# Second head's rows loaded one stage early, weight tiles queued behind heads, two norms with tokens on partitions, first attention scores issued in the projections

## The chip, the cores and the metric

The kernel runs on one core of a Trainium2 chip. The metric is the time of one execution in microseconds; the kernel before takes 2970.73 us (median of three runs, 2969.41 to 2974.12). Engines are named as in the profile: PE is TensorE (PEld its weight loads), DVE is VectorE, ACT is ScalarE, POOL is GpSimd, SP issues nearly all DMAs.

## The reference

Two blocks on 512 tokens of width 2048. The first norms the input and projects it to an S5 recurrence with a gated unit, four heads of differential attention and four heads of attention to 256 memory tokens, each with a gate; their outputs go through `w_out`, are normed and added. The second block has two layers over the 512 tokens and 256 context tokens, and a last norm. Cut to what this change touches:

```python
def rmsnorm(x, g):                       # mean over the 2048 features of a token
    var = jnp.mean(x32 * x32, axis=-1, keepdims=True)
    return x32 * lax.rsqrt(var + 1e-6) * g

# first block
q = apply_rope(q_d, cos, sin)            # four heads, each a pair of 64 channels
k = apply_rope(k_d, cos, sin)
y_d = diff_attention(q, k, v, lam, ...) * silu(g_d)
x = x + rmsnorm(mix @ w_out, norm_post)  # the "first norm" below

# second block, per layer
q, k, v, up, uf, g = split_proj(h @ w_in[l])
s = einsum(q, k) * 128 ** -0.5           # 8 heads, 2 groups of keys
...
return rmsnorm_2(x, final_norm_g)        # the "final norm" below
```

## The kernel before

Activations lie with features on partitions and tokens along the row: a chunk of 128 features by 512 tokens is one operand, and 16 chunks make a row of tokens. Every large product is split into a high and a low part, so each weight tile (1 MB, 128 outputs by 2048 inputs) is first copied to a rounded high part by ScalarE, and then VectorE (or GpSimd) subtracts it to give the low part; TensorE does three products per chunk. `raw` has four slots for weight tiles as they come from DRAM, `w_hi` and `w_lo` two each.

The program is a row of blocks, one per stage. Within a block each engine has its own stream, written by hand, and the streams wait for one another by counting semaphores; at the end of a block all engines meet at a barrier. Nothing reorders a stream, DMAs neither: SP issues them in program order, and a wait in its stream holds back all that stands behind it. `wait_ge(s.h, s.at(n))` waits until the n-th event of this use of the semaphore; the bases are advanced on the host at the end of each function.

The stages that the change touches, in order:

`glu` (line 1228), the gated units. TensorE multiplies the glu weights; VectorE and ScalarE gate. Near its end the first differential head is prepared: `load_first` (1223) has loaded its queries, keys and values to `FIRST_Q`, `FIRST_K`, `FIRST_V`; VectorE multiplies them by the sine table (line 1345) and then the cosine table (1347), each adding one to `q_done`, TensorE rotates (1372) and VectorE adds (1325). SP's stream ends with the stores of the two Fourier matrices (1254) and the wait for them.

`middle_attention` (1613), four differential and four memory heads, each of four units of 128 queries. TensorE per unit: the scores two units on (1705, with the mask added by 1709), the turned weights of this unit (1734), the rows of the last (1744). At the first unit of a head it also rotates the next head's queries and keys (1721); the operands come from GpSimd, which multiplies by cosine (1808) and sine (1810), four products a head, and then does the head's gate (1814, 1816). VectorE adds the rotated parts (1937), takes the maximum (1944), and combines a unit's two softmaxes (1963). SP first issues four gate rows, then three tiles of `w_out` (1667), then per head the next queries (1671) after its first rotation, the next keys (1673) after the second, and the next values (1675). The tiles are first read by ScalarE at unit 24 of 32.

`projections` (2187), once per layer. It begins with norms over the features. TensorE sums the squares over the partitions by a product with a matrix of ones (`sum_of`), so that the sum stands in every partition; ScalarE first converts weight tile 1 (2414) and then takes the root of 512 columns (2416); VectorE takes the reciprocal of 512 columns (2505). In layer 0 VectorE then scales the 16 chunks (2510), GpSimd adds the block's input to each (2695) after it has made the low part of weight tile 1 (2688), ScalarE squares each for the next norm (2424), TensorE sums the squares (2743) and multiplies the context tokens (`context`). In layer 1 the one norm leads straight to the projections. The stage ends with the 36 weight tiles; while they run, SP has already loaded the attention's first queries, keys and values (2363).

`layer_attention` (1390), once per layer, eight heads of six units (layer 1: four). TensorE starts with `scores(0)`, `scores(1)`, `values(0)` (lines 1487 to 1489; scores are line 1455). SP's stream starts:

```python
sp.dma_start(g_sb[0], proj2[28])     # 1436, gate of head 0
sp.dma_start(mix_sb, mixd[0])        # 1438
for n in range(1, 4):
    sp.dma_start(raw[:, n, :], then(n))   # 1442, three weight tiles
sp.dma_start(q_sb[1], proj2[1])      # 1425, queries of head 1
sp.dma_start(k_sb[1], proj2[9])      # 1427
```

`final_norm` (2864) is a block of its own: sum (2868, 2869), root (2874), reciprocal of 512 columns (2880), 16 scalings (2884), and four stores of 1 MB, each after four scalings.

## Time and profile before

| | |
|---|---|
| runs shown, median | 2970.73 us |
| profiled execution | 2971.86 us |
| its span, first to last instruction | 2970.1 us |
| granted TensorE clock, mean | 0.981 |
| busy: PE, PEld, DVE, ACT, POOL | 95%, 75%, 51%, 33%, 16% |
| DMA | 447 MB, 151 GB/s over the span |

The profile comes from one execution. Its page gives the busy time of each engine, the span in 40 slices, the chain of work that ended last, and the costliest groups of instructions. The granted clock is in shares of full speed; TensorE runs at one of two levels, 2.4 GHz (1.0) and 1.2 GHz (0.5), and a value between is a mean over a stretch. Beside the page, the trace answers for a stretch of time: the timeline in order of time, busy time and clock by windows, waits by releaser, and DMA issues with the time to landing. A PE entry is one pass: a product of full-precision operands shows as two entries, one of rounded operands as one. A line number is a line of the kernel before. Times of the timeline count from the start of the span.

### The profile page before, as it was taken

The numbers are of one execution on the slowest core, as the hardware profiler recorded it, in microseconds if no ns is written. First come the engines' busy times: TensorE is split into PE (matmuls) and PEld (weight loads), VectorE is DVE, ScalarE is ACT, GpSimd is POOL, SyncE is SP. The second block draws the span as 40 slices with busy tenths as digits, with TensorE's granted clock in tenths as the row PEclk, the third lists the DMA queues.
The fourth block names the chain that finished last, engine by engine and source line by source line (L and its number), as shares of the span: only waits on it lengthen the run. The fifth ranks groups of instructions, "written<-read, shape, count | busy, mean of one in ns | idle before, by whom it ended". The sixth has DMA issues, their size and how long they took to land. (4 is left out here: it accounts for less than half of the span.)

```text
span 2970.1 us, 36237 instructions
## 1 busy us (share of the span) xinstructions
PE 2818.9 (95%) x14018; PEld 2224.1 (75%) x14018; DVE 1514.0 (51%) x2062; ACT 990.7 (33%) x1717; POOL 488.0 (16%) x597
## 2 busy tenths in 40 slices
PE   7899999999779989999999999999989999989997
PEld 5666666668458868888888877788878877867785
DVE  6587778777663551135523436322253385546334
ACT  4444444445353342112212126311142222226321
POOL 2454444423331040000000002100010000002000
PEclk9999999999889999999999999999999999999998
DMA  5577777774232242233333342322313444441421
GB/s 184 193 293 302 299 277 310 297 291 171 101 102 93 99 156 90 92 130 121 120 105 117 123 156 67 115 92 84 124 46 108 151 165 149 150 171 61 163 100 56
DMA packets 111687, 447.20 MB, mean 151 GB/s; under 512 B 11440, under 2 KB 19760, under 8 KB 76208
## 3 DMA queue, kind: packets, MB, share of 16 engines
q1 hardware_dynamic: 111536, 445.16, 41.2%
q8 instruction: 98, 1.61, 0.2%
q14 instruction: 53, 0.43, 0.0%
HBM read 375.25 MB, written 69.86 MB: 150 GB/s over the span
## 5 line engine op out<-in xcount | busy, mean ns | idle before, releaser
L2780 PE MATMUL ps<-h_hi,w_hi 128*128 128x512 f32 x1600 | 576.9, 361 | 0.0
L2781 PE MATMUL ps<-h_lo,w_hi 128*128 128x512 f32 x1600 | 565.2, 353 | 0.0
L2782 PE MATMUL ps<-h_hi,w_lo 128*128 128x512 f32 x1600 | 561.4, 351 | 0.0
L398 PE MATMUL ps<-h_hi,w_hi 128*128 128x512 f32 (+1 forms) x1152 | 412.0, 358 | 12.1 <-PEq L1418 4.6
L399 PE MATMUL ps<-h_lo,w_hi 128*128 128x512 f32 (+1 forms) x1152 | 411.8, 357 | 0.0
L400 PE MATMUL ps<-h_hi,w_lo 128*128 128x512 f32 (+1 forms) x1152 | 409.8, 356 | 0.0
L2780 PEld LDWEIGHTS ps<-h_hi,w_hi 128*128 128x128 f32 x1600 | 301.9, 189 | 49.8 <-issue 6.2
L2781 PEld LDWEIGHTS ps<-h_lo,w_hi 128*128 128x128 f32 x1600 | 301.6, 189 | 46.6 <-issue 6.2
L2782 PEld LDWEIGHTS ps<-h_hi,w_lo 128*128 128x128 f32 x1600 | 300.7, 188 | 43.6
L2556 DVE TENSOR_TENSOR w_lo<-raw,w_hi 128x2048 fp32r<-128x2048 f32 x64 | 146.4, 2288 | 312.0 <-ACT w_hi L2456 311.9
L398 PEld LDWEIGHTS ps<-h_hi,w_hi 128*128 128x128 f32 x1152 | 219.5, 190 | 46.3 <-issue 10.8
L400 PEld LDWEIGHTS ps<-h_hi,w_lo 128*128 128x128 f32 x1152 | 218.9, 190 | 31.8
L399 PEld LDWEIGHTS ps<-h_lo,w_hi 128*128 128x128 f32 x1152 | 219.4, 190 | 30.5
L2409 ACT ACTIVATE xw<-ps 128x512 f32<-128x512 f32 x88 | 42.1, 517 | 593.5 <-PE ps L2782 552.9
L1505 POOL TENSOR_TENSOR h_lo<-xw,h_hi 128x768 fp32r<-128x768 f32 (+1 forms) x16 | 25.4, 1588 | 1234.8 <-ACT h_hi L1553 1234.8
L1121 PE MATMUL ps<-h_hi,w_hi 128*128 128x512 f32 x512 | 203.9, 398 | 15.4 <-DVE w_lo L1028 8.0
L1123 PE MATMUL ps<-h_hi,w_lo 128*128 128x512 f32 x512 | 200.6, 392 | 0.0
L1122 PE MATMUL ps<-h_lo,w_hi 128*128 128x512 f32 x512 | 200.4, 391 | 0.0
L2131 ACT ACTIVATE wide<-xw 128x512 f32<-128x512 f32 (+3 forms) x48 | 33.8, 703 | 480.2 <-DVE stat L2155 417.3
L2147 DVE SCALAR_TENSOR_TENSOR xw<-ps,mods,xw 128x512 f32 (+3 forms) x48 | 31.8, 662 | 255.4 <-PE ps L400 223.5
L357 DVE TENSOR_TENSOR w_lo<-raw,w_hi 128x2048 fp32r<-128x2048 f32 x52 | 119.8, 2304 | 75.3 <-ACT w_hi L323 75.3
L1121 PEld LDWEIGHTS ps<-h_hi,w_hi 128*128 128x128 f32 x512 | 96.7, 189 | 58.6 <-DVE w_lo L1028 21.7
(394 smaller groups left out, 4716.5 us busy)
## 6 DMA issues: line engine op xcount, KB each, us to landing
raw<-w_in SPq DMA_DIRECT2D x112, 1024.0 KB, 5.2
raw<-ada_w SPq DMA_DIRECT2D x96, 1024.0 KB, 8.6
raw<-w_out SPq DMA_DIRECT2D x48, 1024.0 KB, 5.0
proj<-xw SPq DMA_DIRECT2D x60, 384.0 KB, 2.5
xw<-proj SPq DMA_DIRECT2D x72, 256.0 KB, 3.8
xw<-proj SPq DMA_DIRECT2D x46, 384.0 KB, 3.4
xw<-resid SPq DMA_DIRECT2D x8, 1536.0 KB, 12.3
proj<-wide SPq DMA_DIRECT2D x32, 256.0 KB, 11.0
```

The costliest lines, as they stand in the source:

```text
L357: dve.tensor_tensor(w_lo[:, j % 2, 0:size], raw[:, j, 0:size], w_hi[:, j % 2, 0:size].bitcast(F32), ALU.subtract).then_inc(lo_done.h, 1)
L398: pe.matmul(a_[q], wh, h_hi[:, h0 + k, lo:hi], start=k == 0, stop=False)
L399: pe.matmul(a_[q], wh, h_lo[:, h0 + k, lo:hi], start=False, stop=False)
L400: ins = pe.matmul(a_[q], wl, h_hi[:, h0 + k, lo:hi], start=False, stop=k == nk - 1)
L1121: pe.matmul(acc, wh, h_hi[:, k, 0:T], start=k == 0, stop=False)
L1122: pe.matmul(acc, wh, h_lo[:, k, 0:T], start=False, stop=False)
L1123: ins = pe.matmul(acc, wl, h_hi[:, k, 0:T], start=False, stop=k == KC - 1)
L2409: act.activation(stage[par][:, a:b], a_, ACT.Copy)
L2556: dve.tensor_tensor(w_lo[:, j % 2, :], raw[:, j, :], w_hi[:, j % 2, :].bitcast(F32), ALU.subtract).then_inc(lo_done.h, 1)
L2780: pe.matmul(a_[q], wh, h_hi[:, k, a:b], start=k == 0, stop=False)
L2781: pe.matmul(a_[q], wh, h_lo[:, k, a:b], start=False, stop=False)
L2782: ins = pe.matmul(a_[q], wl, h_hi[:, k, a:b], start=False, stop=k == KC - 1)
```

## The change

Five edits; the semaphore bases of the new counts are advanced with the others.

1. SP loads the second head's queries and keys at the end of `glu`, after the third and fourth event of `q_done`, and `middle_attention` no longer does so.
2. The tiles 0 to 2 of `w_out` are issued one by one behind the values of heads 1, 2 and 3, instead of all ahead of head 1's rows.
3. In layer 0's first norm the products are turned round: each 128 tokens' squares are the stationary operand and one column of ones the moving one, so that the sums stand with tokens on partitions, in 4 columns of one bank. Root and reciprocal take these 4 columns. TensorE then spreads the reciprocals back over all partitions by four products with the identity. For both layers ScalarE's root now stands ahead of the conversion of weight tile 1.
4. `final_norm` does the same; the factor is read from PSUM.
5. `scores(0)` of both `layer_attention` stages moves to the end of TensorE's stream in `projections`.

```diff
@@ glu, SP
                     sp.wait_ge(four_st.h, four_st.at(32))
+                    for q, (dst, r) in enumerate(((FIRST_Q, 17), (FIRST_K, 21))):
+                        sp.wait_ge(q_done.h, q_done.at(3 + q))
+                        sp.dma_start(dst, proj[r]).then_inc(loaded[q].h, 16)
@@ layer_attention, PE
-                    scores(0)
                     scores(1)
                     values(0)
@@ middle_attention, SP
-                    for n in range(3):
-                        sp.dma_start(raw[:, n, :], then(n)).then_inc(raw_full[n].h, 16)
                     for i in range(1, 2 * H):
                         if i < H:
-                            sp.wait_ge(rot_done.h, rot_done.at(2 * i - 1))
-                            sp.dma_start(q_sb, proj[16 + i]).then_inc(loaded[0].h, 16)
-                            sp.wait_ge(rot_done.h, rot_done.at(2 * i))
-                            sp.dma_start(k_sb, proj[20 + i]).then_inc(loaded[1].h, 16)
+                            if i > 1:
+                                sp.wait_ge(rot_done.h, rot_done.at(2 * i - 1))
+                                sp.dma_start(q_sb, proj[16 + i]).then_inc(loaded[0].h, 16)
+                                sp.wait_ge(rot_done.h, rot_done.at(2 * i))
+                                sp.dma_start(k_sb, proj[20 + i]).then_inc(loaded[1].h, 16)
                             sp.wait_ge(m3.h, m3.at(i))
                             sp.dma_start(v_t[0], proj[24 + i]).then_inc(loaded[2].h, 16)
+                            sp.dma_start(raw[:, i - 1, :], then(i - 1)).then_inc(raw_full[i - 1].h, 16)
@@ projections, with roots, invs = stat[:, 0:TB], stat[:, 8:8 + TB]; ACT
+                    act.wait_ge(sum_ready.h, sum_ready.at(1))
+                    if l:
+                        act.activation(rms, bank(4), ACT.Sqrt, bias=lam[:, 7:8], scale=1.0 / D).then_inc(rms_ready.h, 1)
+                    else:
+                        act.activation(roots, bank(4)[:, 0:TB], ACT.Sqrt, bias=lam[:, 7:8], scale=1.0 / D).then_inc(rms_ready.h, 1)
                     act.wait_ge(raw_full[1].h, raw_full[1].at(16))
                     act.activation(w_hi[:, 1, :], raw[:, 1, :], ACT.Copy).then_inc(hi_done.h, 1)
-                    act.wait_ge(sum_ready.h, sum_ready.at(1))
-                    act.activation(rms, bank(4), ACT.Sqrt, bias=lam[:, 7:8], scale=1.0 / D).then_inc(rms_ready.h, 1)
@@ DVE
                     dve.wait_ge(rms_ready.h, rms_ready.at(1))
-                    dve.reciprocal(bank(5), rms).then_inc(st.step(), 1)
-                    dve.wait_ge(st.sem, st.now)
+                    if l:
+                        dve.reciprocal(bank(5), rms).then_inc(st.step(), 1)
+                        dve.wait_ge(st.sem, st.now)
+                    else:
+                        dve.reciprocal(invs, roots).then_inc(inv_ready.h, 1)
+                        dve.wait_ge(spread.h, spread.at(1))
@@ PE
-                    sum_of(bank(4), 0, T)
                     if l:
+                        sum_of(bank(4), 0, T)
                         sum_of(sums_c, T, W)
                     else:
+                        for q in range(TB):
+                            pe.matmul(bank(4)[:, q:q + 1], acc_sq[:, q * P:(q + 1) * P], ones[:, 0:1], start=True, stop=False)
+                            ins = pe.matmul(bank(4)[:, q:q + 1], tmp[:, q * P:(q + 1) * P], ones[:, 0:1], start=False, stop=True)
+                        ins.then_inc(sum_ready.h, 1)
+                        pe.wait_ge(inv_ready.h, inv_ready.at(1))
+                        for q in range(TB):
+                            ins = pe.matmul(bank(5)[:, q * P:(q + 1) * P], invs[:, q:q + 1].to_broadcast([P, P]), ident[:],
+                                            start=True, stop=True)
+                        ins.then_inc(spread.h, 1)
                         for k in range(KC):
                             context(0, k)
@@ end of PE's stream
+                    pe.wait_ge(loaded[0].h, loaded[0].at(16))
+                    pe.wait_ge(loaded[2].h, loaded[2].at(16))
+                    pe.wait_ge(staged.h, staged.at(IN2 - 1))
+                    for a, b in both:
+                        ins = pe.matmul(psum[0][:, a:b], q_next[:, 0:P], k_next[:, a:b], start=True, stop=True)
+                    ins.then_inc(s_ready.h, 1)
@@ final_norm, the same sums and spreading in PE (banks 0 and 1), root of 4 columns in ACT; DVE
-                    dve.reciprocal(rstd[:, 0:T], tmp[:, 0:T]).then_inc(st.step(), 1)
-                    dve.wait_ge(st.sem, st.now)
+                    dve.reciprocal(invs, roots).then_inc(inv_ready.h, 1)
+                    dve.wait_ge(spread.h, spread.at(1))
                     for k in range(KC):
                         x = xk[:, k, 0:T]
-                        dve.scalar_tensor_tensor(x, x, col("final", k), rstd[:, 0:T], ALU.mult, ALU.mult).then_inc(m1.h, 1)
+                        dve.scalar_tensor_tensor(x, factor, col("final", k), x, ALU.mult, ALU.mult).then_inc(m1.h, 1)
```

## Rows read from the trace of the kernel before

**Rows 1.** The timeline around the first rotation: start, duration, engine, line, shapes [idle before]

```profile
763.56 1.22 PE L1709 MATMUL ps<-wide,ident_sb 128*128 128x128 f32 x4
...
769.36 0.35 DVE L1963 SCALAR_TENSOR_TENSOR xw<-xw,wide 128x128 f32<-128x128 f32 x1
...
770.32 0.27 PE L1734 MATMUL ps<-ident_sb,xw 128*128 128x128 f32 x1
...
771.74 0.29 DVE L1973 COPY xw<-ps 128x128 f32<-128x128 f32 x1
...
777.43 1.26 POOL L1808 TENSOR_TENSOR xw<-xw,wide 128x512 f32<-128x512 f32 x1 [27.98 <-DMA xw<-proj]
...
780.18 2.05 PE L1721 MATMUL ps<-xw,rot_sb 128*128 128x512 f32 x2 [9.58 <-POOL xw L1810]
...
785.01 2.08 PE L1705 MATMUL ps<-xw 64*128 64x512 f32 x4
...
785.73 0.16 DVE L1958 RECIPROCAL wide<-wide 128x2 f32<-128x2 f32 x1
```

**Rows 2.** DMA view, issues: all, and from 766.1 to 766.5; us to landing

```profile
xw<-proj SPq DMA_DIRECT2D x72, 256.0 KB, 3.8
...
xw<-proj SPq DMA_DIRECT2D x1, 256.0 KB, 11.2
```

**Rows 3.** The timelines of ScalarE, GpSimd and VectorE, first norm of layer 0

```profile
1058.06 1.91 ACT L2414 ACTIVATE w_hi<-raw 128x2048 fp32r<-128x2048 f32 x1 [0.28 <-PEq L257]
...
1060.04 4.62 POOL L2688 TENSOR_TENSOR w_lo<-raw,w_hi 128x2048 fp32r<-128x2048 f32 x1 [118.46 <-ACT w_hi L2414]
...
1065.09 19.74 POOL L2695 TENSOR_TENSOR xw<-xw,raw 128x512 f32<-128x512 f32 x16 [0.42 <-DVE xw L2510]
...
1064.19 10.63 DVE L2510 SCALAR_TENSOR_TENSOR xw<-ps,cv,xw 128x512 f32<-128x512 f32 x16
```

**Rows 4.** The timeline, start of layer 0's attention

```profile
1754.37 5.46 PE L1455 MATMUL ps<-xw 128*128 128x512 f32 x8 [3.04 <-PEq L2267]
...
1756.51 0.48 SPq L1425 DMA_DIRECT2D wide<-proj  x1
...
1762.88 0.85 PE L1472 MATMUL ps<-ident_sb,xw 128*128 128x128 f32 x6 [1.69 <-DVE xw L1585]
...
1770.97 1.46 PE L1455 MATMUL ps<-xw,wide 128*128 128x512 f32 x4
```

**Rows 5.** Issues of the DMA view from 1756.4 to 1756.9

```profile
wide<-proj SPq DMA_DIRECT2D x1, 384.0 KB, 12.3
```

**Rows 6.** The timeline of TensorE, start of layer 1's attention

```profile
2665.00 2.93 PE L1455 MATMUL ps<-xw,wide 128*128 128x512 f32 x4 [4.07 <-DMA wide<-proj]
```

**Rows 7.** The chain that ended last: start us, us, what

```profile
2948.31 1.10 PE ps L2868 x2
...
2951.02 3.36 DVE wide L2880
```

**Rows 8.** The timeline, end of the gated stage

```profile
758.07 1.28 DVE L1347 TENSOR_TENSOR xw<-xw,wide 128x512 f32<-128x512 f32 x2
```

**Rows 9.** The timeline, second and third head

```profile
799.29 1.13 PE L1721 MATMUL ps<-xw,rot_sb 128*128 128x512 f32 x2 [1.21 <-DVE xw L1937]
...
801.40 1.27 POOL L1810 TENSOR_TENSOR xw<-xw,wide 128x512 f32<-128x512 f32 x1
...
801.51 1.58 DVE L1963 SCALAR_TENSOR_TENSOR xw<-xw,wide 128x384 f32<-128x384 f32 x1
...
816.62 0.62 DVE L1963 SCALAR_TENSOR_TENSOR xw<-xw,wide 128x384 f32<-128x384 f32 x1
```

**Rows 10.** The same timelines, first norm of layer 1

```profile
2172.96 0.69 ACT L2416 ACTIVATE wide<-ps,lam_sb 128x512 f32<-128x512 f32 x1 [0.26 <-PE ps L2734]
...
2179.99 1.28 POOL L2699 TENSOR_TENSOR h_lo<-xw,h_hi 128x512 fp32r<-128x512 f32 x1 [4.01 <-ACT h_hi L2433]
```

**Rows 11.** Windows view: us, busy PE, PEld, DVE, ACT, POOL, clock, DMA, GB/s

```profile
790.00:880.00 90.00, 65.72 (x340) 45.32 (x341) 66.38 (x185) 49.39 (x164) 34.70 (x39) 0.92 0.19 59
```

More of the change, by code:

```diff
@@ L2867, in _ @@
                 def _(pe):
-                    pe.matmul(bank(0), ones[:], acc_sq[:, 0:T], start=True, stop=False)
-                    pe.matmul(bank(0), ones[:], tmp[:, 0:T], start=False, stop=True).then_inc(m3.h, 1)
+                    for q in range(TB):
+                        pe.matmul(bank(0)[:, q:q + 1], acc_sq[:, q * P:(q + 1) * P], ones[:, 0:1], start=True, stop=False)
+                        ins = pe.matmul(bank(0)[:, q:q + 1], tmp[:, q * P:(q + 1) * P], ones[:, 0:1], start=False, stop=True)
+                    ins.then_inc(m3.h, 1)
+                    pe.wait_ge(inv_ready.h, inv_ready.at(1))
+                    for q in range(TB):
+                        ins = pe.matmul(factor[:, q * P:(q + 1) * P], invs[:, q:q + 1].to_broadcast([P, P]), ident[:], start=True, stop=True)
+                    ins.then_inc(spread.h, 1)
                 @block.scalar
```

8 lines of the change are left out of this document (5 added, 3 removed).

## The prediction

> **What bounds the kernel now.** I read the page first (TensorE is busy in nearly every slice, and the chain that ended last holds only the last 10 us), so a change pays only where TensorE, or the end of the program, stands still. Then I read the timeline around each edit. Everywhere else the stages hand over at barriers, so a microsecond won inside a stage moves all later stages by a microsecond.
>
> Start of the differential heads: TensorE finishes turning unit 0's weights at 770.32 + 0.27 and then idles 9.58 us until 780.18, where it rotates the second head's queries [rows 1]. The releaser is GpSimd, which starts its four multiplications at 777.43, at once when the queries land. These 256 KB took 11.2 us [rows 2], as three 1 MB weight loads lie ahead of them in SP's queue; GpSimd minus 11.2 gives the issue, 766.2.
>
> First norm of the first layer: ScalarE converts weight tile 1 (1058.06, 1.91 us), then takes the root when TensorE's sums are there. GpSimd subtracts tile 1's low part (1060.04, 4.62 us, so to 1064.66) and at 1065.09 begins 16 additions that run without a gap for 19.74 us [rows 3]. Each addition also needs VectorE's scaled row, but GpSimd is the pacemaker: VectorE's 16 rows take 10.63 us against 19.74.
>
> Start of the two attention stages: in layer 0 TensorE runs eight products in 5.46 us at the low clock; four of them are `scores(0)`. The next head's first product stands at 1770.97, and its queries were issued at 1756.51 and took 12.3 us, so they are there at 1768.8 [rows 4, 5]. In layer 1 the same product waits 4.07 us for its DMA, to 2665.00 [rows 6].
>
> End: sums at 2948.31, reciprocal over 512 columns from 2951.02 for 3.36 us, so scaling begins at 2954.4, 6.1 us after the sums began [rows 7]. Scaling and the four stores behind it are unchanged.
>
> **Part A, second head's rows and the weights' place.** The two loads are now issued in the gated stage when the cosine products have read the buffers. These two are 1.28 us from 758.07 [rows 8], so the loads go out at about 758.8 and 759.4, with nothing ahead of them, and with the 3.8 us that 256 KB take in the middle [rows 2] they are there about when the head stage starts, near 763, where they cost nothing or a few tenths. SP waits there for VectorE products that end before the stage does; only the stage's end is queued behind it, and that waits for VectorE anyway. GpSimd starts at 763.0 instead of 777.43: four multiplications, then two for the first gate, six by 1.26 us and a little between them, to 770.8.
>
> This has a price. The combination L1963 over 384 columns takes 0.62 us with GpSimd idle (816.62), and 1.58 us when it meets a GpSimd product (801.40 to 802.67) [rows 9]: it finishes about 0.4 us after GpSimd. Unit 0's combination, at 769.36, now meets GpSimd's last gate product, to 770.8, and ends near 771.1 instead of 769.7 [rows 1]. Its transposes follow to 771.5, then the first rotation. VectorE meanwhile does unit 1's combination and unit 2's maximum; before, this ended with a copy at 771.74 + 0.28 [rows 1]. 1.3 us later is 773.3, then the rope addition, 0.7, so the second rotation starts at 774.0. It needs 1.13 us less a little [rows 9] and the scores follow at 775.0, where 785.01 stood [rows 1]: **10.0 us gained**. Without the collision it would be 773.7, 11.3 us gained; with one more collision of 1.3 us, 8.7. Low end taken: 8.5.
>
> The Trainium skill ("SBUF — State Buffer", section "SBUF: two separate sides") says a VectorE instruction with two SBUF inputs and a GpSimd one exclude each other for a whole instruction. By that rule alone the loser could wait a full 1.3 us at each of the two combinations that GpSimd's six products span; the trace agrees with the blocking (1.58 against 0.62), and the sum would be the 8.7 just given.
>
> Weights: tiles 0 to 2 now follow each head's values in SP's queue. Tile 0 goes out before unit 0's transposes, so before 770.3, and the next queries after the first rotation, near 772.6; alone in the queue 1 MB is mostly through by then. The tile is first read at unit 24 of 32. Priced at nothing; if a head's queries did fall behind a tile, a head would lose up to 5 us, and three heads 15.
>
> **Part B, first norm.** For the sums, two products of 512 columns (four instructions) become eight of one column (16 instructions, each with its own weight load). No row has such a width. The nearest are the transposes with the same load: six in 0.85 us at the high clock, 0.14 each [rows 4], and four in 1.22, 0.30 each, at the low one [rows 1]. Start-to-start the first is 0.11 us, so 16 take 1.8 us with the last one's latency, against some 2.0 now (two of the four instructions took 1.10 [rows 7]). Bounds: 0.05 each, 1.0 us, to 0.30 each, 4.9 us.
>
> The Trainium skill ("TensorE: Matmul & The Clock Gate", section "LDWEIGHTS") puts a load of 128 columns at 128/1.2, so 107 ns whatever streams behind it. By that price 16 pairs would take 1.7 us plus latency, the same sum; no row here shows the single column.
>
> Root and reciprocal shrink to 4 columns. The reciprocal of 2 columns is 0.16 us [rows 1] against 3.36; for the root, between 0.16 and the 0.69 of 512 columns [rows 10], I take 0.3. Eight products of 128 columns then spread the factors: 1.1 us, low clock 2.4. VectorE's scaling thus starts near 1061.8, 2.4 us early. **But nothing waits for it.** ScalarE's tile conversion now stands behind the root: it starts at 1058.08 + 1.8 + 0.35 = 1060.2 instead of 1058.06. GpSimd's subtraction follows at 1062.2 and ends at 1066.8, and the 16 additions begin there, at 1066.85 against 1065.09: **1.8 us lost**; bounds 0.9 to 4.9 with the sums' bounds. The context products that queue behind the spreading on TensorE end near 1068, just before the first square.
>
> In layer 1 only ScalarE's order changes. The root is where it was (2172.96 to 2173.65 [rows 10]), the conversion and subtraction end at 2173.65 + 1.91 + 0.07 + 4.5 = 2180.1, where GpSimd's next work starts at 2179.99 after 4.01 us of idling: 0.1 us once, absorbed by later idling. Nothing.
>
> **Part C, first scores.** Four of the eight products move ahead of the barrier, where TensorE has nothing to do while ScalarE and VectorE empty the last tile; at the high clock half of their 2.7, so 1.4 us, of the 3.04 that it idled there [rows 4]. That frees half of 5.46, 2.7 us or more, at the front. In layer 0 this is capped by the query load: 1770.97 becomes 1768.9, **2.1 us gained**, and all that follows is TensorE's own stream. In layer 1 the load already ends last, at 2665.0, and starts at the same moment of the stage as before: nothing. Bounds 0 to 2.2, as a landing has no reason to come sooner.
>
> **Part D, final norm.** New chain: 1.8 (sums) + 0.3 + 0.16 + 1.1 (spreading) + 0.1 for one more handover = 3.5 us against 6.1: **2.6 us gained**. Bounds: 4.9 + 0.7 + 0.2 + 2.4 + 0.1 = 8.3, so 2.2 lost, to 1.0 + 0.3 + 0.16 + 1.1 + 0.1 = 2.7, so 3.4 gained. The scaling reads its factor from PSUM now, as the first norm's rows do at 0.66 us each [rows 3], the pace of 1 MB of output in 2.7 us; taken at nothing, and 16 times a tenth at worst.
>
> **Sum.** 10.0 - 1.8 + 2.1 + 2.6 = 12.9 us. The profiled execution took 2971.86 (span 2970.10), so 2958.9 by its own time. It lies 1.13 above the median 2970.73 of the runs shown, so the median after should be 2957.8.
>
> **Rivals.**
> 1. *Part A is eaten by a new late transfer or by GpSimd.* If each of the three heads finds its queries behind a weight tile, or VectorE is blocked at more units, A is worth about 5 and the total 8: 2963. For it: 11.2 us for 256 KB behind weights. Against: each tile goes out while SP still waits for the next rotation.
> 2. *The narrow products are dear.* At 0.30 each B loses 4.9 and D loses 2.2: 10.0 - 4.9 + 2.1 - 2.2 = 5.0, so 2966. For it: no row shows them, and TensorE has just stood idle. Against: in the final norm the wide sums still ran at the high clock (1.10 us for two [rows 7]; by 5.46 us for four such and four half as wide [rows 4] the low one needs about 1.8).
> 3. *The change does not do what it says.* If GpSimd still starts near 777, A is 0 and 2.9 remain: 2968. Against: at 777.43 only the load was late.
> 4. *Slower: the clock.* From 790 to 880 the stage has 65.7 us of TensorE work at a mean clock of 0.92 [rows 11]. Were the denser start to leave this stage at the low level, that work could take up to twice as long, 65.7 us more, and 2971 + 53 = 3024 at the extreme. It decides from the point where a fifth of that work (13 us) runs at half speed for want of clock. Against: the clock was low only where TensorE had idled, and idling is what goes.
> 5. *More than forecast*: no collision, high-clock start, layer 1 also gaining: about 16, 2955.
>
> **How the numbers follow.** Forecast, gain 10.5 to 15: 0.60. Rival 1: 0.12. Rival 2: 0.12. Rival 5: 0.06. Rival 3: 0.05. Rival 4: 0.05. A measurement of this kernel tells about 0.2%, 5.9 us, from no change. Forecast, rivals 1 and 5 and three quarters of rival 2 are faster: 0.87. Rest of rival 2 and rival 3 are within: 0.08. Slower: 0.05. Range 2953 to 2965.5: it takes in the forecast with its bounds, rival 1 and rival 5, and leaves out rivals 3 and 4 and the dear end of 2.
>
> **What would show it.** A: the 9.58 us gap gone, GpSimd's first product at about 763, the rotation near 771.5, and L1963 of unit 0 longer than 1 us. B: additions starting 1.8 us later after the stage's first product, reciprocal gone, VectorE's rows early and idle behind them. C: in layer 0 head 1's first product now named as waiting for its load; in layer 1 the same wait grown from 4.07 by some 3 us with its end unmoved. D: 3.5 us from first sum to first scaled row. The prediction is wrong if a gap of more than 3 us opens in the heads, if the narrow sums take over 3 us, or if layer 1's attention moves.

## The result: 0.3% faster, 9 to 10 us where 12.9 were forecast

The kernel after ran in 2964.57 us (median of 20 runs, 2953.93 to 2969.97), the kernel before beside it in 2973.66 (20 runs, 2968.12 to 2977.4). The ratio is 0.9967, 95% interval 0.9959 to 0.9975: 9.8 us less, between 7.4 and 12.2; by the medians 9.1. The forecast was 12.9 us less and 2957.8 us, with a range of 2953 to 2965.5. The direction, the range and the place of each gain held; two terms of the sum were too large. By the medians the gain lies below the 10.5 to 15 of the forecast's own case and just above the 8 of rival 1; its interval takes in parts of both. The time is 6.8 us above the forecast: 3.8 of these are missing gain, and 2.9 are the kernel before, whose median is 2973.66 over 20 runs where the forecast took 2970.73 from three.

The profiled execution of after has a span of 2962.8 us (2970.1 before), at the same mean clock of 0.981. First, the timeline of after where the second head's queries are rotated (start us, us, engine, line, shapes, idle before it and releaser). It answers [rows 1]. Line numbers of after and of the later kernels are a few lines off those of before.

```profile
763.28 1.26 POOL L1813 TENSOR_TENSOR xw<-xw,wide 128x512 f32<-128x512 f32 x1 [13.59 <-POOLq L1242]
763.38 0.69 PE L1710 MATMUL ps<-xw 64*128 64x128 f32 x4 [3.55 <-PEq L1242]
...
769.76 1.26 POOL L1821 TENSOR_TENSOR xw<-xw 128x512 f32<-128x512 f32 x1
769.76 1.65 PE L1710 MATMUL ps<-xw 64*128 64x384 f32 x4 [1.39 <-ACT xw L1859]
769.94 1.09 DVE L1965 SCALAR_TENSOR_TENSOR wide<-wide 128x1 f32<-128x1 f32 x1
...
771.07 0.35 DVE L1968 SCALAR_TENSOR_TENSOR xw<-xw,wide 128x128 f32<-128x128 f32 x1
...
771.34 1.22 PE L1714 MATMUL ps<-wide,ident_sb 128*128 128x128 f32 x4
...
772.57 1.63 PE L1726 MATMUL ps<-xw,rot_sb 128*128 128x512 f32 x2
...
776.03 1.13 PE L1710 MATMUL ps<-xw 64*128 64x512 f32 x4
...
776.94 1.25 DVE L1965 SCALAR_TENSOR_TENSOR wide<-wide 128x1 f32<-128x1 f32 x1
```

GpSimd starts 0.1 us before TensorE's first product of the stage, and the gap of 9.58 us is gone. The second head's first scores (776.03) stand 12.65 us after that first product (763.38); before it was 785.01 - 763.14 = 21.87.

The timelines of after in layer 0's first norm, which answer [rows 3]:

```profile
1051.02 0.35 PE L2754 MATMUL ps<-ones_sb,wide 128*128 128x1 f32 x2 [1.94 <-PEq L257]
...
1052.97 0.26 ACT L2424 ACTIVATE stat<-ps,lam_sb 128x4 f32<-128x4 f32 x1 [2.26 <-PE ps L2755]
1053.13 1.90 ACT L2426 ACTIVATE w_hi<-raw 128x2048 fp32r<-128x2048 f32 x1
...
1055.11 4.61 POOL L2702 TENSOR_TENSOR w_lo<-raw,w_hi 128x2048 fp32r<-128x2048 f32 x1 [120.58 <-ACT w_hi L2426]
1055.49 7.99 DVE L2524 SCALAR_TENSOR_TENSOR xw<-ps,cv,xw 128x512 f32<-128x512 f32 x12 [2.04 <-PE ps L2760]
...
1059.67 19.78 POOL L2709 TENSOR_TENSOR xw<-xw,raw 128x512 f32<-128x512 f32 x16
```

The 16 narrow passes, each with its own weight load, take 1.9 us, the conversion waits for the root behind them, and the additions start 1059.67 - 1051.02 = 8.65 us after the first sum; before it was 1065.09 - 1058.08 = 7.01.

The timelines of after at the start of the two attention stages, which answer [rows 4] and [rows 6]:

```profile
1763.66 1.56 PE L1459 MATMUL ps<-xw,wide 128*128 128x512 f32 x4 [1.62 <-DMA wide<-proj]
...
2655.48 2.93 PE L1459 MATMUL ps<-xw,wide 128*128 128x512 f32 x4 [7.62 <-DMA wide<-proj]
...
2659.48 3.68 PE L1488 MATMUL ps<-xw,wide 128*128 128x256 f32 x12
```

In both layers head 1's first product now waits for its queries: in layer 0 newly, 1.62 us, in layer 1 for 7.62 instead of 4.07.

The chain that ended last (start us, us, what), which answers [rows 7]:

```profile
2942.58 0.35 PE ps L2901 x2
...
2944.83 0.19 DVE stat L2918
...
2945.06 2.09 PE ps L2906 x8
...
2947.18 3.38 DVE xw L2922 x5
```

From the first sum to the first scaled row it is 4.60 us, where 6.10 stood. The reciprocal fell from 3.36 to 0.19 as forecast; the spreading, forecast at 1.1, takes 2.09.

**A ledger by stages.** One execution's span can't price parts of a few us: up to the heads' stage all these kernels run the same code but for two loads, and yet TensorE's first product of that stage stands anywhere from 756.13 to 767.91 us in the 14 profiles. So I read the distance between two marks, from the timelines of TensorE (all us):

| stretch | part | before | after |
|---|---|---|---|
| heads' first product to second head's first scores | A | 21.87 | 12.65 |
| heads' first product to first product of the output projection | A | 116.65 | 109.27 |
| norm's first sum to first product of a latent tile, layer 0 | B | 34.40 | 36.08 |
| that product to head 1's first product, layer 0 | C | 678.49 | 676.56 |
| norm's first sum to head 1's first product, layer 1 | C | 495.49 | 496.57 |
| final norm's first sum to first scaled row | D | 6.10 | 4.60 |

A 7.4 - B 1.7 + C 1.9 + D 1.5 = 9.1 us, counting layer 1's as nothing (a reason for that below). The medians say the same 9.1, but that the two agree so closely is luck, as each column is one execution. The other 12 profiles contain many of these stretches with unchanged code, and show how far each repeats:

| part | same code as before | same code as after |
|---|---|---|
| A, to the output projection | none | 107.36 to 109.42 in eight |
| B | 34.40 in `a_alone`, 35.81 in `short_before` | 36.05 to 36.09 in six, 37.24 in `q_first` |
| C, layer 0 | 678.50 and 678.51 | 675.17 to 676.52 in six |
| C, layer 1 | 495.11 and 495.50 | 495.08 to 496.26 in five |
| D | 7.66 in `a_alone`, 6.10 in `short_before` | 4.16 to 5.70 in eight |

So C in layer 0 is worth 1.9 to 3.3 us, and C in layer 1 is within 1.5 us of nothing. B costs 1.7 us where the sums run at the high level; where they run mostly at the low one it costs 1.4 (37.24 - 35.81). D gives 0.4 to 3.5 us, by the level of the clock on either side. The 116.65 us from which A is counted rest on one execution.

The span's 7.3 differs from the sum by what untouched stretches did in the one execution: 1.8 and 1.5 us less from layer 0's head 1 over the output projection to layer 1's norm, 1.1, 1.2 and 2.6 more from there to the final norm.

### The profile page after: what moved, and what is told of

The parts are those of the page before. It is cut to its first block and busy times, and to the rows that moved or that the text cites. A ratio compares the mean times of both kernels' runs of the same rounds, so it can differ in the third digit from the quotient of the medians.

```text
span 2962.8 us, 36319 instructions
## 1 busy us (share of the span) xinstructions
PE 2820.2 (95%) x14058; PEld 2230.3 (75%) x14058; DVE 1508.9 (51%) x2062; ACT 990.0 (33%) x1717; POOL 488.3 (16%) x597
## 5 line engine op out<-in xcount | busy, mean ns | idle before, releaser
L2804 PEld LDWEIGHTS ps<-h_hi,w_hi 128*128 128x128 f32 x1600 | 301.9, 189 | 49.8 <-issue 6.2
L398 PEld LDWEIGHTS ps<-h_hi,w_hi 128*128 128x128 f32 x1152 | 218.9, 190 | 48.8 <-issue 10.8
L924 POOL TENSOR_TENSOR xw<-xw 128x32 f32<-128x32 f32 (+3 forms) x128 | 99.5, 777 | 256.6 <-ACT xw L980 256.6
```

The costliest lines, as they stand in the source:

```text
L398: pe.matmul(a_[q], wh, h_hi[:, h0 + k, lo:hi], start=k == 0, stop=False)
L924: pool.tensor_tensor(er[:, m:2 * m], gt[0][:, 0:m], gt[1][:, 0:m], ALU.subtract).then_inc(st.step(), 1)
L2804: pe.matmul(a_[q], wh, h_hi[:, k, a:b], start=k == 0, stop=False)
```

## The experiments

Theory L is this ledger; the rivals are the forecast's terms (Theory F) and, for single stretches, what each expectation names.

**Part A alone** (`a_alone`): the kernel before with the first two edits of the change.

```diff
 the kernel before, with only
+                        sp.dma_start(dst, proj[r]).then_inc(loaded[q].h, 16)      # glu, rows 17 and 21
+                            sp.dma_start(raw[:, i - 1, :], then(i - 1)).then_inc(raw_full[i - 1].h, 16)
```

> The kernel before with part A alone (second head's rows loaded in the gated stage, weight tiles 0 to 2 behind the heads' values). Theory L, the ledger read from the two profiles: A is worth 9.2 us at scores(3), of which 0.8 goes when GpSimd's first product for the third head meets VectorE's tiny ratio product, and 0.8 more in the memory units by clock phases; 7.4 us at the start of the output projection, so 7 to 8.5 us in the time. All other parts together are then worth about 1. Theory F, the forecast's terms: A is worth 10.0 us and the other parts lose what is missing. They part at 9 us in the trace's stage, from the stage's first product to the first product of the output projection.

Measured: 2962.07 us against 2973.85, ratio 0.996 (0.9946 to 0.9973), 8 to 16 us less. The stage has 12.92 us to the second head's scores and 107.36 to the output projection, 9.3 less than before. By the bound of 9 us that was set, Theory F won this run. It is the exception, though: in the eight other kernels that contain A unchanged the distances to the output projection are 109.27 (after), 109.04, 109.02, 108.52, 109.24, 109.42, 109.19 and 109.19, so that over the nine A is worth 7.2 to 9.3 us, 7.7 in the mean. What sets `a_alone` apart lies behind the second head's scores, and is taken up with the short products below. That the rest of the change is worth little beside A stands in either theory, and the times of the two kernels overlap.

**The tiles' place** (`tiles_old`): after, with tiles 0 to 2 ahead of the heads again.

```diff
+                    for n in range(3):
+                        sp.dma_start(raw[:, n, :], then(n)).then_inc(raw_full[n].h, 16)
-                            sp.dma_start(raw[:, i - 1, :], then(i - 1)).then_inc(raw_full[i - 1].h, 16)
```

> The kernel after, with weight tiles 0 to 2 issued at the start of the heads' stage, as before, and only the second head's rows early. Theory T: the early rows do all of part A, and the tiles' place is worth nothing; the second head's values and the third head's queries (wanted some 10 us into the stage) now have 3 MB ahead of them, which at the rate of before (256 KB behind them in 11.2 us) are through about 12 us after the stage's start, so the third head's products on GpSimd start at most 1 us later: heads' stage within 1 us of the 109.3 us of the kernel after. Rival: the tiles' place is part of the gain, the third head's queries land late and the stage is 3 to 5 us longer.

Measured: 2964.22 us, ratio 0.9978 (0.9967 to 0.9988); the stage takes 109.10 us to the output projection. Theory T held: in this stage the early rows are all of part A, and moving the tiles is worth nothing.

**The gate's products held back** (`gate_late`):

```diff
                     def silu(j):
                         pool.wait_ge(tanh_g.h, tanh_g.at(j + 1))
+                        if j == 0:
+                            pool.wait_ge(roped.h, roped.at(3))
```

> The kernel after, with GpSimd's two products for the first gate held until the second head's queries are rotated and added (one wait on VectorE's count), so that only the four rotary products stand beside units 0 and 1. Theory G: VectorE's 128x1 ratio product and its first combination of the stage are then not blocked (0.22 and 0.35 us instead of 1.09 and 0.35, or 0.73 and 1.44), and the third head's first scores... the second head's first scores stand 0.9 to 1.3 us earlier, 11.4 us after the stage's first product instead of 12.6. Rival: the held products block another VectorE instruction further on (the small one of the next units), and the stage's length to the output projection stays at 109 us.

Measured: 2961.59 us, ratio 0.9963 (0.9951 to 0.9975). The timeline of this kernel:

```profile
773.70 0.92 PE L1710 MATMUL ps<-xw 64*128 64x384 f32 x4 [1.38 <-ACT xw L1861]
773.88 0.22 DVE L1967 SCALAR_TENSOR_TENSOR wide<-wide 128x1 f32<-128x1 f32 x1
774.13 0.35 DVE L1970 SCALAR_TENSOR_TENSOR xw<-xw,wide 128x128 f32<-128x128 f32 x1
...
775.21 1.02 PE L1726 MATMUL ps<-xw,rot_sb 128*128 128x512 f32 x2
...
778.51 1.13 PE L1710 MATMUL ps<-xw 64*128 64x512 f32 x4
...
786.85 1.22 PE L1714 MATMUL ps<-wide,ident_sb 128*128 128x128 f32 x4
```

VectorE is unblocked (0.22 and 0.35), and the scores stand at 778.51 - 767.91 = 10.60 us, more than Theory G asked for. But the same rows show another difference: TensorE is at its high level here (0.92 for the scores and 0.71 for the mask products, against 1.65 and 1.22 in after). And by 786.85 it is at the low one (1.22), so that the output projection comes after 109.42 us, as ever. Which of the two, collision or clock, made the 2 us, the next pair tells.

**Nobody in VectorE's way** (`short_before`, `short_after`): GpSimd's rotary and gate products of the stage run over 64 of 512 columns in both kernels. The other 448 columns keep their old values, so both kernels leave out part of the work, and only their times mean something.

```diff
-                            pool.tensor_tensor(dst, x, cos1, ALU.mult).then_inc(q_done.h, 1)
+                            pool.tensor_tensor(dst[:, 0:64], x[:, 0:64], cos1[:, 0:64], ALU.mult).then_inc(q_done.h, 1)
```

The diff shows the first of the four products, in the kernel before; the other three, and the same four in the kernel after, are changed alike.

> The kernel before, with GpSimd's rotary and gate products in the heads' stage over 64 columns instead of 512, so that the rest of the rows keeps its old values. The pair with the next run asks whether the gain at the second head's first scores reaches the stage's end where GpSimd holds up nobody. Here GpSimd still starts when the queries land, 14.3 us into the stage, but needs some 1 us for four products instead of 5.3: TensorE's gap shrinks from 9.6 to about 6 us and the second head's first scores stand 17.5 us after the stage's first product instead of 21.87.

> The kernel after with the same short products. Its first scores of the second head stand 11.0 to 11.5 us after the stage's first product (12.65 with full products), as the forecast's case without a collision has it. Theory K (collisions): what the kernel after gives back between these scores (9.2 us ahead of before) and the output projection (7.4 us ahead) is VectorE instructions blocked by GpSimd; with short products the lead over the other run at the output projection is the lead at these scores, within 0.4 us. Theory P (clock): it goes by TensorE's low clock in other places than before, and 1 to 2 us are given back here too.

Measured, one run each (2964.46 and 2953.71 us; spans 2962.7 and 2951.9): the scores stand at 20.24 and 12.65 us, the output projection at 114.72 and 105.77. The timeline of `short_after`:

```profile
767.09 1.65 PE L1710 MATMUL ps<-xw 64*128 64x384 f32 x4 [1.39 <-ACT xw L1859]
...
767.52 0.35 DVE L1968 SCALAR_TENSOR_TENSOR xw<-xw,wide 128x128 f32<-128x128 f32 x1
...
768.67 1.22 PE L1714 MATMUL ps<-wide,ident_sb 128*128 128x128 f32 x4
...
769.68 0.42 PE L1739 MATMUL ps<-ident_sb,xw 128*128 128x128 f32 x1
769.89 1.53 PE L1726 MATMUL ps<-xw,rot_sb 128*128 128x512 f32 x2
```

Both of my numbers for the scores fell. In `short_before` they stand at 20.24 us, not at 17.5: TensorE's gap shrank from 9.58 to 5.90 as expected, but in part because the work ahead of it ended later, at the low level, and the first rotation waits for only two of GpSimd's four products, so that it starts 1.6 us earlier (15.41 instead of 17.04) and not 4.3. In `short_after`, without any collision, the scores are at 12.65 us still, not at 11.0 to 11.5. Unit 0's combination ends at 767.87, but its transposes start at 769.68, because TensorE's own scores and mask products ahead of them run at the low level. The windows view says so (stretch; us, busy PE, PEld, DVE, ACT, POOL, clock, DMA share, GB/s): first the same stretch of work of `short_after`,

```profile
767.09:769.89 2.80, 2.80 (x9) 1.72 (x10) 1.58 (x6) 0.85 (x4) 0.00 (x0) 0.50 1.01 391
```

then of before,

```profile
768.92:770.59 1.67, 1.67 (x9) 0.88 (x9) 1.43 (x6) 0.86 (x4) 0.00 (x0) 1.00 0.98 383
```

and of `gate_late`.

```profile
773.70:775.20 1.50, 1.50 (x9) 0.96 (x10) 1.25 (x6) 0.86 (x4) 0.00 (x0) 1.00 0.95 330
```

So the 12.65 us is the low level: 2.80 us for the work that took 1.67 and 1.50 at the high one, and 1.53 to 1.63 for a rotation that took 1.02. At the low level the collision costs nothing, as TensorE is later than VectorE.

At the high level the collision does cost. In `q_first`, described below, part A and all of GpSimd's products are unchanged, and the same work runs at a clock of 1.00:

```profile
770.46 1.45 DVE L1966 SCALAR_TENSOR_TENSOR xw<-xw,wide 128x128 f32<-128x128 f32 x1
...
771.97 0.37 PE L1737 MATMUL ps<-ident_sb,xw 128*128 128x128 f32 x1 [0.72 <-DVE xw L1966]
...
772.14 1.91 PE L1724 MATMUL ps<-xw,rot_sb 128*128 128x512 f32 x2
```

VectorE's combination takes 1.45 us instead of 0.35, TensorE waits 0.72 us for it, and the rotation starts 8.03 us after the stage's first product (764.11), 0.7 later than the 7.30 of `gate_late`; `c_layer0` shows the same (1.44, 0.52 and 8.13). But then the level falls, the rotation takes 1.91 us, and the scores stand at 12.73 and 12.83. In all ten kernels that load the rows early, with full products and the gate's in their place, they stand at 12.57 to 12.92: in eight the low level comes ahead of the first rotation, in these two with it. Only in `gate_late` is it absent from both.

My number for the pair at the output projection missed as well. With short products the lead of after over before is 7.6 us at the scores and 9.0 at the output projection, it grows; with full products it is 9.2 and falls to 7.4. Theory K held in that nothing is given back where GpSimd holds up nobody, and it missed its 0.4 us. Theory P, which asked for 1 to 2 us given back here too, fell. The growth of 1.4 us fits the low level at the mark itself: the scores and the mask products behind them take 2.08 and 1.22 us in `short_before`, 1.13 and 0.71 in `short_after`.

That full products lose what short ones do not is one pair of profiles. The windows view from the second head's scores to the output projection adds to it; before, after, and `a_alone`:

```profile
785.01:879.79 94.78, 70.43 (x364) 48.07 (x364) 71.15 (x192) 49.67 (x164) 39.39 (x43) 0.91 0.19 59
```

```profile
776.03:872.65 96.62, 69.66 (x364) 47.72 (x364) 72.09 (x192) 49.78 (x164) 39.66 (x42) 0.93 0.25 81
```

```profile
774.23:868.67 94.44, 70.21 (x364) 47.83 (x364) 70.85 (x192) 49.70 (x164) 39.13 (x42) 0.92 0.24 81
```

The same 192 instructions keep VectorE busy for 72.09 us in after and for 70.85 in `a_alone`, the kernel that gave nothing back. Over the kernels with the early rows and full products the stretch grows with this busy time, from 94.44 us at 70.85 over 95.69 at 71.02 and 96.31 at 71.64 to 98.82 at 72.96 (`gate_late`), and not with the clock, which is 0.93 in after, 0.95 at 96.39 us (`conv_first`) and 0.92 at 94.44. That fits the collisions; it does not prove them the only cause, as the stretch grows by 2.2 us where the busy time grows by 1.2. One such place is VectorE's second tiny product in the timeline of after, 1.25 us at 776.94, beside GpSimd's first product for the third head. The same product in the timeline of before:

```profile
785.92 0.47 DVE L1960 SCALAR_TENSOR_TENSOR wide<-wide 128x1 f32<-128x1 f32 x1
```

**Weight tile 1 converted first** (`conv_first`):

```diff
+                    act.wait_ge(raw_full[1].h, raw_full[1].at(16))
+                    act.activation(w_hi[:, 1, :], raw[:, 1, :], ACT.Copy).then_inc(hi_done.h, 1)
                     act.wait_ge(sum_ready.h, sum_ready.at(1))
                     ...
-                    act.wait_ge(raw_full[1].h, raw_full[1].at(16))
-                    act.activation(w_hi[:, 1, :], raw[:, 1, :], ACT.Copy).then_inc(hi_done.h, 1)
```

> The kernel after, with ScalarE converting weight tile 1 ahead of the root in the norm stages, as in the kernel before. Theory B: the conversion behind the root is all that part B cost, so GpSimd's subtraction starts 1.9 us earlier and its 16 additions start some 7.0 us after the stage's first sum instead of 8.65, 1.7 us less in the time. In layer 1 nothing. Rival: the sums (16 narrow products, 1.9 us) end just as the conversion ends, so the root waits a few tenths and the context products are late, which the additions would need: nothing gained.

Measured: 2959.25 us, ratio 0.9947 (0.9931 to 0.9963). The timelines of ScalarE, GpSimd and TensorE:

```profile
1047.29 1.91 ACT L2421 ACTIVATE w_hi<-raw 128x2048 fp32r<-128x2048 f32 x1 [0.28 <-PEq L257]
1047.31 0.35 PE L2754 MATMUL ps<-ones_sb,wide 128*128 128x1 f32 x2 [1.93 <-PEq L257]
...
1049.27 0.26 ACT L2426 ACTIVATE stat<-ps,lam_sb 128x4 f32<-128x4 f32 x1
1049.28 4.54 POOL L2702 TENSOR_TENSOR w_lo<-raw,w_hi 128x2048 fp32r<-128x2048 f32 x1 [118.45 <-ACT w_hi L2421]
...
1053.77 19.84 POOL L2709 TENSOR_TENSOR xw<-xw,raw 128x512 f32<-128x512 f32 x16
```

The additions start 6.46 us after the first sum: 2.2 less than after (8.65), and 0.55 less than before (7.01), because VectorE's first row, which kept them idle for 0.42 us before [rows 3], is now early. Theory B held, and its number was low by those 0.5. From the first sum to the first latent product it is 33.94 us, against 36.08 and 34.40; `best1` and `best2`, which have the same order, take 33.92 and 33.96. The conversion (1.91) and the 16 passes (1.9) end together, and the root waits for nothing.

**Part C in layer 0 only** (`c_layer0`):

```diff
                     if l:
+                        scores(0)          # layer 1: at the start of attention, as before
```

> The kernel after, with head 0's first scores in the projections in layer 0 only; in layer 1 they are computed at the start of attention, as before. Theory C: in layer 1 the query's landing ends the wait in either case, at the same moment of the stage; the longer idling (7.62 instead of 4.07 us) leaves the first products behind it longer at the low clock (12 in 3.68 us instead of 2.76), so this kernel is 1 to 1.5 us faster than the kernel after, and its first 12 products take 2.8 us. Theory F (the forecast): no difference, and the 12 products' time moves with the clock's own phase, also where the wait is short. The time alone can hardly tell 1 us; the wait and the 12 products in the trace can.

Measured: 2961.19 us, ratio 0.9958 (0.9944 to 0.9972). TensorE's timeline of this kernel, then that of `tiles_old`, which has part C in both layers:

```profile
2659.81 2.93 PE L1459 MATMUL ps<-xw,wide 128*128 128x512 f32 x4 [5.73 <-DMA wide<-proj]
...
2663.81 3.48 PE L1488 MATMUL ps<-xw,wide 128*128 128x256 f32 x12
```

```profile
2655.75 2.93 PE L1459 MATMUL ps<-xw,wide 128*128 128x512 f32 x4 [7.12 <-DMA wide<-proj]
...
2659.32 2.76 PE L1488 MATMUL ps<-xw,wide 128*128 128x256 f32 x12
```

My Theory C fell. The 12 products run slowly (3.48) without part C in layer 1, and at full speed (2.76) with it and a wait of 7.12. From head 1's first product to the output projection it is 106.13 us here and 105.85 in after, but 104.66 in `tiles_old`. The 1.1 us that after seemed to lose ahead of head 1 are not part C's either: this kernel takes 496.61 us there without it, and five with it take 495.08 to 496.26. So part C in layer 1 shows no worth in either direction, as forecast, and what moves is in part the level of the clock behind the wait.

**The query ahead of the weight tiles** (`q_first`), in both attention stages:

```diff
                             sp.dma_start(k_sb[1], proj2[9]).then_inc(loaded[3].h, 16)
+                            for n in range(1, 4):
+                                sp.dma_start(raw[:, n, :], then(n)).then_inc(raw_full[n].h, 16)
...
-                        if i == 0:
-                            for n in range(1, 4):
-                                sp.dma_start(raw[:, n, :], then(n)).then_inc(raw_full[n].h, 16)
```

> The kernel after, with the three 1 MB weight tiles of both attention stages issued behind head 1's queries and keys instead of ahead of them. Theory Q: the 12 us that these 384 KB take are the tiles ahead of them, so with about 4 us the query is there before TensorE asks for it: in layer 0 the wait of 1.62 us goes, in layer 1 the wait of 7.62 us goes with the low clock behind it (12 products in 3.68 us instead of 2.76); 10 to 11 us less than the kernel after, 20 less than before. Rival: the landing is slow for another reason (the stores of the last projections, many small descriptors of a 768-column row), then under 3 us is gained; second rival: the tiles are now late for the output projection, then a wait of TensorE for weights opens there. The tiles have some 120 us, so I hold this one for unlikely.

Measured: 2950.2 us, ratio 0.9918 (0.9904 to 0.9932): 24 us less than before and 14 less than after by the medians. No other single edit here is worth as much. The timeline of TensorE in layer 1:

```profile
2650.56 1.53 PE L1457 MATMUL ps<-xw,wide 128*128 128x512 f32 x4
```

The DMA view of the query's issue, 256 KB (KB, us to landing), in this kernel, then in after:

```profile
wide<-proj SPq DMA_DIRECT2D x1, 256.0 KB, 3.9
```

```profile
wide<-proj SPq DMA_DIRECT2D x1, 256.0 KB, 12.5
```

No wait is left in either layer: 7.2 us less than after to head 1's first product in layer 1, and 2.9 less behind it, where the low level no longer follows the idling. In layer 0 it is 1.0 less, which is inside the 675.17 to 676.56 of the kernels with the late query. No wait for tiles opened. Theory Q held. By these marks the gain is 11.1 us; the 3 us more of the medians are not accounted for.

**The same without part C** (`q_first_no_c`): `scores(0)` back at the stage's start.

> Both attention stages with head 1's queries and keys ahead of the weight tiles, parts A, B and D, but without part C: head 0's first scores are at the stage's start in both layers. Theory C: with the query early nothing caps part C, so without it each layer is 2.7 us longer to head 1's first product, 5 us over the kernel with the query early and part C (2950.2 us), so 2955 us. Rival: TensorE is then held by the softmax chain of VectorE and ScalarE and not by its own products, part C is worth under 1 us a layer there as well, and this kernel takes 2951 us.

Measured: 2956.18 us, ratio 0.9951 (0.9939 to 0.9964): 6 us over `q_first` by the medians, 10 by the ratios, as the kernel before took 2971.3 us beside this one and 2973.85 beside `q_first`. Layer 0: 677.88 against 675.53, 2.35 longer to head 1's first product; layer 1: 491.33 against 489.40, 1.9, and 0.9 behind it. Together 5.1. Theory C's count of the part held: with the query in time, part C is worth some 2.6 us a layer, which its expectation put at 2.7. Against `best1` and `best2` it is 1.8 and 3.5 us in layer 0 and 2.9 in layer 1.

**Both mends** (`best1`: `q_first` with `conv_first`), and **an occupied end** (`warm` on the kernel after, `best2` on `best1`):

```diff
@@ last out_projection, TensorE, behind its last product
+                        for q in range(8):
+                            pe.matmul(bank(7)[:, 0:P], ones[:], ident[:], start=True, stop=True)
@@ final_norm, TensorE, between sums and spreading
+                    for q in range(2):
+                        pe.matmul(bank(2)[:, 0:P], ones[:], ident[:], start=True, stop=True)
```

> The kernel after, with head 1's queries and keys ahead of the weight tiles in both attention stages, and weight tile 1 converted ahead of the root. Both gains are in different stages and every stage hands over at a barrier, so they add: 9 us (as in the profile, 1.0 in layer 0 and 8 in layer 1) and 2.1 us under the kernel after: 2953 us by the kernel after's 2964, or 0.991 times the kernel before's time. If the clock's phases take the second, 0.992.

> The kernel after, with products of 128 columns that nobody reads, in a bank nobody uses: eight (0.11 us per instruction, two each, 1.8 us) behind the last product of the last output projection, where TensorE otherwise idles 2.0 us, and two between the final norm's sums and the spreading, where it idles 0.57 us. Theory W: the spreading's 2.08 us are the low clock, and the clock fell for want of work in these gaps; busy through them, the spreading takes 1.1 us and the chain from the first sum to the first scaled row 3.6 us instead of 4.2 to 5.7. Rival: the clock falls by its own phase or for the light work of single columns, and the spreading stays at 2.08 us; third way: the extra products reach into the chain and cost their own 0.2 to 0.4 us.

> The kernel with the query early and the tile converted first (2948.4 us, 0.9923 of before), and the idle products of the run before in the end. By Theory W 1 us less, 2947 us, ratio 0.992; the rival says the same time as without them. A difference of 1 us is below what the times tell; the chain from the first sum to the first scaled row is what I read.

Measured: `best1` 2948.4 us, 0.9923 (0.9908 to 0.9937), with 33.92 us in the norm and 488.39 to head 1 in layer 1, so both mends stand in their stretches, though the ratio shows nothing of the second (0.9918 for `q_first`); `warm` 2958.97 us, 0.9965 (0.9952 to 0.9978); `best2` 2946.4 us, 0.9926 (0.9912 to 0.9939). The spreading in `warm`, and then in `best2`, which has the same products around it:

```profile
2937.00 0.96 PE L2908 MATMUL ps<-ident_sb,ones_sb 128*128 128x128 f32 x4
2937.75 2.03 PE L2911 MATMUL ps<-ident_sb,stat 128*128 128x128 f32 x8
```

```profile
2923.59 1.16 PE L2909 MATMUL ps<-ident_sb,stat 128*128 128x128 f32 x8
```

The spreading is 2.03 us at the low level and 1.16 at the high one. Keeping TensorE busy did not decide which: in `warm` the clock fell all the same, in the middle of the extra products. Theory W is half right (the term's size is the clock) and half wrong (idling in these gaps is not all that drops it); what does, I can't say. In the nine profiles with this chain and no extra products the spreading takes 1.64 to 2.08 us: 1.16 is seen in `best2` alone. The three kernels with the query early and part C are the fastest of all, and their times do not tell them apart.

## Why the prediction was right, and where it was not

- **Part A, forecast 10.0, measured 7.4** (7.2 to 9.3 over the nine kernels). The loads landed 2.8 us after their issue at 759.07, GpSimd started with the stage and the gap vanished, as forecast. The step that failed is "Its transposes follow to 771.5, then the first rotation". It took TensorE's two stretches of work ahead of the transposes at the high level of before. They ran at the low one, so the rotation stood at 772.57 and the scores at 776.03 instead of 775.0: 9.2 us gained there. In after the collision fell on the 128x1 product (1.09 us, 0.22 unblocked) and cost nothing at that place; the sign that the combination would take over 1 us did not come (0.35). In `q_first` it did come (1.45), and there the rotation stood where the forecast's step has it, 8.03 us into the stage against 771.5 - 763.14 = 8.4; what failed there is the next step, "It needs 1.13 us less a little", as both rotations ran at the low level (1.91 and 2.08). The collision was read rightly, and the clock was the term left out, in either order. That before showed the high level ahead of the transposes was chance: `short_before`, where GpSimd had not started either, showed the low one there (1.65 and 1.22 us instead of 0.92 and 0.71). The forecast's no-collision case, 11.3, is what `gate_late` shows at the high level (21.87 - 10.60), where it was again gone by the stage's end. The second miss: the forecast ended at the scores. From there to the output projection 1.8 us go, and nothing goes in the short pair; the sum had no term for it. Rival 1 named GpSimd, but for a loss of 5.
- **The tiles' move, forecast nothing**: nothing, by `tiles_old`.
- **Part B, forecast 1.8 lost, measured 1.7.** Each step came out: 16 passes in 1.9 us (0.11 a pass), conversion behind the root, additions later, VectorE early and idle. It holds for sums at the high level: in `short_before` the old sums ran at the low one, and the old additions started 8.39 us after the first sum. "Nothing waits for it" was true only in the changed order; with the conversion first, VectorE's earliness is worth the 0.5 us seen in `conv_first`.
- **The narrow products' low-level price**: rival 2 put it at 0.30 a pass, from the transposes. It is 0.21: in the final norms of `conv_first` and `c_layer0`, where the clock fell among the sums, two successive starts are 0.43 us apart for two passes, and the chain takes 5.70 and 5.68 us. The Trainium skill ("TensorE: Matmul & The Clock Gate", section "LDWEIGHTS") prices a load of 128 columns at 107 ns; the trace agrees at the high level (0.11) and not at the low one (0.21).
- **Part C, forecast 2.1 in layer 0 and nothing in layer 1; measured 1.9 (to 3.3 in other profiles), and 0 within 1.5.** The cap by the query's landing was right: the wait of 1.62 us is new, and gone in `q_first`. In layer 1 the wait grew by 3.55 us, 3 forecast.
- **Part D, forecast 2.6, measured 1.5.** The sign, 3.5 us from first sum to first scaled row, was missed: 4.60. The mis-sized term is the spreading, 1.1 forecast and 2.09 measured, at the clock's low level in after and in `warm`. At the high level the chain takes 3.68 us (2924.78 - 2921.10 in `best2`), close to the 3.5 of the forecast. The forecast took the high level because the wide sums ran there [rows 7]. In `a_alone`, where the clock fell among the wide sums, the old chain took 7.66 us, against 5.70 for the new one in that state: 2.0 gained. Old and new do not meet the low level alike: the old chain has no work of TensorE behind its sums, the new one has the spreading.
- **Rival 4, the low clock in the heads' stage as a whole**, did not come; the low level cost 1 us here and 1 us there instead, in both terms that missed. None of the three signs of being wrong came: no gap over 3 us opened in the heads, the narrow sums took 1.9 us, and layer 1 moved by no more than it does between profiles of one code.

## What to carry to other kernels

A term of TensorE's work behind an idle stretch needs two prices, one for each level of the clock. No row of one profile says which applies: one stretch ran at the low level in ten of the 14 profiles here and at the high one in four, and before happened to be one of the four. A gain ends where the stage ends: follow it to the next barrier, past every place where the neighbour that now runs earlier meets someone else. And where a profile names a small load as the last to arrive, look first at what was issued just ahead of it: three tiles of 1 MB in front of 256 KB cost 11 us by the marks and 14 by the medians, more than the whole change gained. The prediction had the two facts, 12.3 us for this load [rows 5] and the rows behind the tiles in SP's stream, and took the landing as given.

## What the runs showed of the hardware

- GpSimd's elementwise products held up VectorE's smallest instructions as well: a 128x1 product took 1.09 and 1.25 us instead of 0.22, and a TENSOR_SCALAR of 128x2 took 1.18 us in `a_alone` (765.24) where 0.17 is its usual time. A RECIPROCAL of 128x2 took 0.17 at 766.69 in `a_alone`, in the middle of a GpSimd product. The forecast had only reckoned with the large combination, which took 1.45 us over 128x128 in `q_first` instead of 0.35.
- The same stretch of TensorE's work ran at 0.50 in ten of the 14 profiles, after and `short_before` among them, and at 0.97 to 1.00 in before, `gate_late`, `q_first` and `c_layer0`. After waits of 5.73, 7.12 and 7.62 us the 12 products behind took 3.48, 2.76 and 3.68 us. Longer idling did not mean a longer stay at the low level.
- The start of the heads' stage lies within 12 us over 14 profiles of kernels that differ before it by at most two loads. Differences under that are seen between marks inside a stage, not in the span.
